# Fifteen turns of a two-block decoder kernel by block transposes and DRAM trips

## What was changed

Fifteen of the 26 turns go the second way: residual chunks 0 to 2 ahead of each FFN, q, f and y of both HGRN2 groups, and merged chunks 0 to 2. DVE transposes the blocks of the two token tiles into a unit (`half_blocks`), POOL stores it to one of two DRAM buffers and loads it (`half_trip`), ACT scales by the gain where there is one and copies (`operand_back`), DVE subtracts. POOL's trips, and ACT's and DVE's steps, are put at slots some 6 to 13 behind the transposes. The third chunk's wait at the start of a stage is split into one for each chunk. The HGRN2 scan starts three and two slots later, the band attention four, and its bias is loaded ahead of q and k. The last group's attention in `R2` starts one slot later. The forget gate's weights lie side by side, 32 wide, so two matmuls a row block do the work of three. The gate's steps of the last FFN pass start one (ACT's) slot earlier, the last down projection takes other banks first, and the tail works one token tile after the other. The core of the diff:

```diff
-        D1_BANKS, D1_TURN, D1_LAST = ..., [BK[0], BK[3], BK[0], BK[3]], [BK[0], BK[1], BK[0], BK[3]]
+        D1_BANKS, D1_TURN, D1_LAST = ..., [BK[0], BK[3], BK[0], BK[3]], [BK[1], BK[0], BK[1], BK[3]]
+        BY_BLOCK = [TN_RES1 + m for m in range(3)] + [TN_HG + n for n in range(6)] + [TN_MERGE + n for n in range(3)] + [TN_RES2 + n for n in range(3)]
-        OUT1 = (... + [(0, 6), (0, 7), (1, 6), (1, 7)]
+        OUT1 = (... + [(0, 6), (1, 6), (0, 7), (1, 7)]
-        OUT1_END = [14, 16, 24, 32]
+        OUT1_END = [15, 16, 24, 32]
+        RES1_X, RES1_AT = [15, 18, 24], [21, 25]
-        HG_AT = [18, 54]
-        AT_AT = [93, 137]
+        HG_AT, HG_Q = [21, 56], [15, 54]
+        AT_AT = [97, 141]
...
-            at = {"mix": 5, "turn_p": 3, "score": 1, "turn_qk": 0} if last else ...
+            begun = (2, 4, 6, 8) if last else (3, 5, 7, 9)
+            after = {"mix": 4, "turn_p": 2, "score": 0, "turn_qk": -1} if last else ...
...
 # tensor
-                        pe.matmul(o, fw_hi[:, kt, :], A_hi[:, kt, :], start=kt == 0, stop=False)
-                        pe.matmul(o, fw_lo[:, kt, :], A_hi[:, kt, :], start=False, stop=False)
-                        m = pe.matmul(o, fw_hi[:, kt, :], A_lo[:, kt, :], start=False, stop=kt == KT - 1)
+                        pe.matmul(o, fw[:, kt, :], A_hi[:, kt, :], start=kt == 0, stop=False)
+                        m = pe.matmul(o, fw[:, kt, :], A_lo[:, kt, :], start=False, stop=kt == KT - 1)
...
-                for m in range(NCH - 1):
-                    if p == OUT1_END[m] + 2:
-                        pe.wait_ge(res1_out, m + 1)
-                        pe.wait_ge(mixed_lo, FOX_H)
-                        turn(chunk_of_resid(m), TN_RES1 + m)
...
-                            pe.wait_ge(turn_dve, TN_RES1 + 3)
+                        if p in (0, 2, 4, 6):
+                            pe.wait_ge(turn_dve, TN_RES1 + p // 2 + 1)
...
-                    if kind in ("turn_q", "turn_f"):
-                        f = kind == "turn_f"
-                        pe.wait_ge(z2_out, 4 * g + 1 + f)
-                        turn(halves(stage_k if f else stage_q), TN_HG + 3 * g + f)
...
-                    if kind == "turn_y":
-                        pe.wait_ge(hg_normed, g + 1)
-                        turn(halves(Z[0]), TN_HG + 3 * g + 2)
...
-                    pe.wait_ge(down1_out, 4 * FFN1 - 1)
-                    pe.wait_ge(turn_dve, TN_DOWN1 + 3)
-                if p == 6:
-                    pe.wait_ge(turn_dve, TN_DOWN1 + 4)
+                    pe.wait_ge(down1_out, 4 * FFN1 - 2)
+                if p in (0, 2, 4, 6):
+                    pe.wait_ge(turn_dve, TN_DOWN1 + p // 2 + 1)
...
+            def last_downs():
+                H = NCH
+                pe.wait_ge(up2_lo, FFN2)
+                for q in range(H):
+                    gemm(R_END - 2, q, A_hi, A_lo, q % 2, D2_LAST[q // 2], q % 2 == 0, q % 2 == 1)
+                pe.wait_ge(down2_out, 4 * FFN2 - 3)
+                for t in range(TT):
+                    for q in range(H, 2 * NCH):
...
+                        if q % 2 == 1:
+                            m.then_inc(tile_done, 1)
...
 # scalar
+            def operand_back(n, src, hi, kt, g=None):
+                nth = BY_BLOCK.index(n)
+                act.wait_ge(half_back, 64 * (nth + 1))
+                if g is not None:
+                    for j in range(JT):
+                        v = src.rearrange("p (a j e) -> p j a e", a=4, j=JT)[:, j]
+                        m = act.activation(v, v, ACT.Copy, scale=gain[:, g + kt + j:g + kt + j + 1])
+                    chain.link(m)
+                act.activation(in_tokens(hi[:, kt:kt + JT, :]), from_quads(src), ACT.Copy).then_inc(turn_act, 1)
...
-                    if last and p == 2 * SPC - 1:
-                        gate_step(0, i)
+                    if last and p >= 2 * SPC - 2:
+                        gate_step(p - 2 * SPC + 2, i)
...
-                gate_step(q + 1, FFN1 - 1)
+                gate_step(q + 3, FFN1 - 1)
...
-                        act.activation(unit(14), turn_ps, ACT.Sigmoid).then_inc(turn_act, 1)
+                        act.activation(as_quads(unit(14)), from_quads(hg_t), ACT.Sigmoid).then_inc(turn_act, 1)
...
 # vector
+            def operand_back(n, src, hi, lo, kt):
+                dve.wait_ge(turn_act, n + 1)
+                dve.tensor_tensor(in_tokens(lo[:, kt:kt + JT, :]), from_quads(src), f32(in_tokens(hi[:, kt:kt + JT, :])),
+                                  ALU.subtract).then_inc(turn_dve, 1)
+            def half_blocks(n, x, src, ready):
+                nth = BY_BLOCK.index(n)
+                dve.wait_ge(*ready)
+                if nth:
+                    dve.wait_ge(half_sent, 16 * nth)
+                for t in range(TT):
+                    m = dve.transpose(block_columns(x, t), src(t).rearrange("p (j b q) -> p b j q", j=JT, b=4))
+                m.then_inc(half_block, 1)
...
+                    if last and p == 2 * SPC - 1:
+                        gate_step(2, i)
...
-                if q == 4:
+                if q == 3:
                     dve.wait_ge(turn_act, TN_VALUE + 1)
...
-                if q == 5:
+                if q == 4:
                     dve.wait_ge(turn_dve, TN_VALUE + 1)
                     dve.tensor_tensor(u_T, u_T, g_T, ALU.mult).then_inc(product, 1)
+                if q == 5:
                     gated_low(FFN1 - 1, B_hi, B_lo)
...
+                    if p == b + 33:
+                        half_blocks(tn_hg(g, 2), y_x[g], lambda t: Z[0][:, t * CW:(t + 1) * CW], (hg_normed, g + 1))
+                    if p == b + 43:
+                        operand_back(tn_hg(g, 2), y_t[g], B_hi, B_lo, g * JT)
+                    for k in range(2):
+                        if p == SPC * (4 * g + k + 1) + 1:
+                            u = (stage_q, stage_k)[k]
+                            half_blocks(tn_hg(g, k), hg_x, lambda t: u[:, t * CW:(t + 1) * CW], (z2_out, 4 * g + k + 1))
...
+            gain_chunk(0)
+            gain_chunk(1)
+            add_tile(0, 2)
+            add_tile(0, 3)
+            gain_tile(0)
+            finish_tile(0)
+            add_tile(1, 2)
+            gain_tile(1)
+            add_tile(1, 3)
+            finish_tile(1)
...
 # gpsimd
+            def half_send(n, x):
+                nth = BY_BLOCK.index(n)
+                pool.wait_ge(half_block, nth + 1)
+                if nth > 1:
+                    pool.wait_ge(half_back, 64 * (nth - 1))
+                pool.dma_start((half_rows, turn_rows)[nth % 2], x).then_inc(half_sent, 16)
+            def half_bring(n, dst, free):
+                nth = BY_BLOCK.index(n)
+                pool.wait_ge(half_sent, 16 * (nth + 1))
+                pool.wait_ge(*free)
+                for b in range(4):
+                    pool.dma_start(dst[32 * b:32 * (b + 1), :].rearrange("p (a e) -> p a e", a=4),
+                                   (half_by_quad, rows_by_quad)[nth % 2][b]).then_inc(half_back, 16)
...
+            half_trip(tn_hg(0, 0), hg_x, hg_t, (gated, FFN1))
+            half_trip(tn_hg(0, 1), hg_x, hg_t, (turn_dve, tn_hg(0, 0) + 1))
+            half_trip(tn_hg(1, 0), hg_x, hg_t, (turn_act, tn_hg(0, 1) + 1))
+            half_send(tn_hg(1, 1), hg_x)
+            head_root(0)
+            half_bring(tn_hg(1, 1), hg_t, (turn_dve, tn_hg(1, 0) + 1))
+            half_trip(tn_hg(0, 2), y_x[0], y_t[0], (hg_mixed, 1))
...
-            norm(4)
+            for t in range(TT):
+                pool.wait_ge(sums, 4 + t + 1)
+                pool.tensor_tensor(rstd[:, t:t + 1], ssum[:, t:t + 1], nothalf[:, 0:1], ALU.pow).then_inc(last_rstd, 1)
```

More of the change, by code:

```diff
@@ L780, in _ @@
                 n, s = divmod(p, SPC)
-                if p == 2 + SPC * n and n:
-                    pe.wait_ge(merged_out, n)
-                    turn(halves(stage_q), TN_MERGE + n - 1)
                 if p == 0:
@@ L841, in _ @@
                 pe.wait_ge(down2_out, 4 * i - 1)
-            downs2(R_END - 2, 0, FFN2, (A_hi, A_lo), D2_LAST)
+            def last_downs():
[6 more added lines that the diff above has]
+                    for q in range(H, 2 * NCH):
+                        if t == 0:
+                            pe.wait_ge(w_lo_ready, RING * (R_END - 2) + q + 1)
+                        o, ts = acc[:, D2_LAST[q // 2][t], :], slice(t * P, (t + 1) * P)
+                        for kk in range(SLOT_K):
+                            wh, wl = (w[:, q % RING, kk * CW:(kk + 1) * CW] for w in (w_hi, w_lo))
+                            kt, last = q % 2 * SLOT_K + kk, q % 2 == 1 and kk == SLOT_K - 1
+                            pe.matmul(o, A_hi[:, kt, ts], wh, start=q % 2 == 0 and kk == 0, stop=False)
+                            pe.matmul(o, A_hi[:, kt, ts], wl, start=False, stop=False)
+                            m = pe.matmul(o, A_lo[:, kt, ts], wh, start=False, stop=last)
+                        if q % 2 == 1:
+                            m.then_inc(tile_done, 1)
```

(10 more changed lines are left out.)

308 lines of the change are left out of this document (189 added, 119 removed).

## The program it belongs to

```python
def first_block(x, ...):
    a = rms_norm(x, mix_norm[0])
    q, k, v, f_logit = split(a @ w_in)             # 16 heads of 128; q, k normed per head
    cum = cumsum(log_sigmoid(f_logit + b_f))       # the decay of the attention
    s = q @ k.T * scale + (cum[:, None] - cum[None, :])
    h = x + causal_softmax(s) @ v @ w_out
    up = rms_norm(h, ffn_norm[0]) @ w_up           # 2 x 5632 columns
    y = conv_b + causal_conv_3_taps(up)
    gate, val = split(y)
    return h + (silu(gate) * val) @ w_down

def second_block(x, ...):
    z = rms_norm(x, norm_mix_w) @ w_in             # 11264 columns
    hq, hf, hi, hg, aq, ak, av, gates = split(z)
    g = lb + (1 - lb) * sigmoid(hf); kk = 1 - g; q = silu(hq) * 128 ** -0.5
    y_a = rms_norm(hgrn2_scan(q, kk, hi, log(g)), hg_norm_w) * silu(hg)
    y_b = chunk_band_attention(aq, ak, av, rel_bias)
    merged = sigmoid(gate_a) * (y_a @ w_branch_a) + sigmoid(gate_b) * (y_b @ w_branch_b)
    h = x + merged @ w_out
    h = h + square(relu(rms_norm(h, norm_mlp_w) @ w_up)) @ w_down
    return rms_norm(h, norm_final_w)
```

## Where the time went without the edit

| | |
|---|---|
| median of three runs | 2572.66 us (2571.8 to 2572.88) |
| profiled execution | 2572.82 us, span 2570.6 us |
| PE matmul busy | 2545.2 us, 99% of the span |
| PE weight loads busy | 2114.7 us, 82% |
| DVE busy | 1628.3 us, 63% |
| ACT busy | 1274.0 us, 50% |
| POOL busy | 173.9 us, 7% |
| mean granted TensorE clock | 0.998 |
| DMA | 530.04 MB, 206 GB/s over the span |

### Its profile

One profiled execution on the slowest core, in us unless ns is written; L12 is line 12 of the kernel. 1 busy time (PEld: TensorE's weight loads), 2 busy tenths in 40 slices (PEclk: granted clock), 3 DMA queues, 4 the chain that ended last, 5 costly groups with the idle time before them and its releaser, 6 DMA issues.

```text
span 2570.6 us, 32628 instructions
## 1 busy us (share of the span) xinstructions
PE 2545.2 (99%) x11604; PEld 2114.7 (82%) x11604; DVE 1628.3 (63%) x1812; ACT 1274.0 (50%) x1609; POOL 173.9 (7%) x289
## 2 busy tenths in 40 slices
PE   8999999999999999999999999999999999999998
PEld 7888888888888888878888888888888888888886
DVE  5666655766666666666677555455565666666665
ACT  5555554655555555554343645454444444444444
POOL 0111100100000000000001000000010000000000
PEclk9999999999999999999999999999999999999999
DMA  7877756877777777755556666665677777777775
GB/s 227 257 204 220 204 170 203 241 225 225 226 223 227 223 223 228 207 170 174 157 151 188 209 194 184 181 191 185 187 238 212 222 211 221 213 219 217 215 219 156
DMA packets 264773, 530.04 MB, mean 206 GB/s; under 512 B 20747, under 2 KB 22131, under 8 KB 264563
## 3 DMA queue, kind: packets, MB, share of 16 engines
q1 hardware_dynamic: 243488, 469.82, 60.7%
q0 software_dynamic: 17152, 54.54, 7.7%
q10 hardware_dynamic: 4051, 4.59, 0.5%
HBM read 501.07 MB, written 27.81 MB: 206 GB/s over the span
## 4 chain that ended last, share of the span: by engine, by line
PE 97%; DVE 1%; DMA 1%; ACT 1%; issue 0%; POOL 0%; ACTq 0%; POOLq 0%; SPq 0%
PE acc L449 31%; PE acc L451 31%; PE acc L450 31%; PE acc L704 1%; PE acc L462 1%; PE acc L557 1%; PE acc L564 0%; DMA scratch<-qk_rows 0%; DVE w_lo L1323 0%; PE acc L579 0%; DVE scratch L1533 0%; DMA raw<-in_w 0%; ACT w_hi L855 0%; PE acc L580 0%; PE acc L741 0%
## 5 line engine op out<-in xcount | busy, mean ns | idle before, releaser
L1323 DVE TENSOR_TENSOR w_lo<-raw,w_hi 128x1024 fp32r<-128x1024 f32 x887 | 1080.4, 1222 | 813.8 <-ACT w_hi L855 811.1
L855 ACT ACTIVATE w_hi<-raw 128x1024 fp32r<-128x1024 f32 x887 | 938.6, 1060 | 1060.3 <-PE acc L451 1001.0
L449 PE MATMUL acc<-w_hi,A_hi 128*128 128x512 f32 x1948 | 769.1, 395 | 0.8 <-issue 0.8
L451 PE MATMUL acc<-w_hi,A_lo 128*128 128x512 f32 x1948 | 758.7, 389 | 0.0
L450 PE MATMUL acc<-w_lo,A_hi 128*128 128x512 f32 x1948 | 758.7, 389 | 0.0
L451 PEld LDWEIGHTS acc<-w_hi,A_lo 128*128 128x128 f32 x1948 | 365.7, 188 | 76.9
L449 PEld LDWEIGHTS acc<-w_hi,A_hi 128*128 128x128 f32 x1948 | 365.9, 188 | 75.8 <-issue 1.4
L450 PEld LDWEIGHTS acc<-w_lo,A_hi 128*128 128x128 f32 x1948 | 365.9, 188 | 73.8
L449 PE MATMUL acc<-w_hi,B_hi 128*128 128x512 f32 x800 | 313.9, 392 | 3.1 <-issue 3.1
L451 PE MATMUL acc<-w_hi,B_lo 128*128 128x512 f32 x800 | 312.1, 390 | 0.0
L450 PE MATMUL acc<-w_lo,B_hi 128*128 128x512 f32 x800 | 311.8, 390 | 0.0
(11 more groups left out here) (184 smaller groups left out, 1240.2 us busy)
## 6 DMA issues: line engine op xcount, KB each, us to landing
raw<-in_up SPq DMA_DIRECT2D x304, 512.0 KB, 4.2
raw<-in_w SPq DMA_DIRECT2D x271, 512.0 KB, 4.1
raw<-in_down SPq DMA_DIRECT2D x216, 512.0 KB, 4.6
raw<-in_wo SPq DMA_DIRECT2D x64, 512.0 KB, 3.9
up_rows<-scratch POOLq DMA_DIRECT2D x21, 512.0 KB, 5.1
scratch<-up_rows POOLq DMA_DIRECT2D x84, 128.0 KB, 5.1
raw<-in_wa SPq DMA_DIRECT2D x16, 512.0 KB, 4.9
raw<-in_wb SPq DMA_DIRECT2D x16, 512.0 KB, 4.7
```

Source lines behind the costliest of these rows:

```text
L449: pe.matmul(o, hi[:, kt, ts], wh, start=first and kk == 0, stop=False)
L451: m = pe.matmul(o, lo[:, kt, ts], wh, start=False, stop=last and kk == SLOT_K - 1)
L855: act.activation(w_hi[:, q % RING, :], raw[:, q % RING, :], ACT.Copy).then_inc(w_hi_ready, 1)
L1323: dve.tensor_tensor(w_lo[:, q % RING, :], raw[:, q % RING, :], f32(w_hi[:, q % RING, :]), ALU.subtract).then_inc(w_lo_ready, 1)
```

## Forecast, written ahead of the run

PE, busy 99% of the span, was taken as the bound. 13.1 + 1.9 + 1.84 + 3.9 + 0.96 - 0.5 + 3.3 = 24.5 us off the median of 2572.66 gave 2548.2 us, range 2544.5 to 2556.

## On the chip

Run time went down by 0.88%.

The changed kernel takes 2550.02 us (median of four runs, 2548.89 to 2552.38) against 2572.77 for the kernel before: a ratio of 0.9912 with an interval of 0.9895 to 0.9929, some 22.7 us faster. The forecast was 2548.2 with a range of 2544.5 to 2556.0. The profiled execution is the longest of the four, 2552.38 us for a span of 2550.6, so the profile shows 20.1 us of gain in the span (its first big matmul, that is one with 512 columns, starts at 7.69 us, 0.8 later than before).

What follows compares the result with a forecast made beforehand.

Steps and rivals of the forecast that it cites:

- the likeliest case: Whole kernel: all terms together give 2548.2 us, own range 2544.8 to 2552.5, chance 0.72.
- tail: Behind PE's last matmul: finishing token tile 0 while PE does tile 1 gains 3.3 us, between 1.5 and 4.8.
- the two level waits: Sign in HGRN2: PE waits at the first level of each group, both under 1 us.
- fifteen turns: Residual, merged and HGRN2 transposes taken off PE: 0.87 us each, 13.1 us gained, replacement work costing nothing.
- forget gate: Forget gate's 48 narrow matmuls become 32: 1.9 us off PE.
- last group's first score: PE's wait for q and k at 308.79: scores one slot later in the output projection save all 1.84 us.
- first FFN's end and the third chunk: Wait before last down projection shrinks to 1.1 us at full clock, gain 3.9; third turned chunk's wait goes, 0.96.
- HGRN2: HGRN2 part: each group waits 0.5 us (0.1 to 2.4) for its forget input's trip; 0.5 us lost against before.
- second attention and its loads: Band attention four slots later, bias loaded ahead of q and k: same order of waits, so no cost.
- Nothing behind a landing: Sign at the trips: ACT stands up to 3 us on some landings, with no PE gap behind.
- trips too long: Rival: late landings hold weights back, eight PE stops of 4.96 us, 15 us slower, 2588 us; slower had chance 0.05.
- The rival in which the waits come back: First FFN's end gains only 1.1 us instead of 3.9, HGRN2 loses 4.1 instead of 0.5: 2554.6 us, chance 0.19.

Runs made afterwards that it cites:

- the second profile: Profile of the changed kernel run once more with nothing changed, as the mark for other runs: 2549.55 us (five runs).
- the run with the slots moved: Changed kernel with last root on ACT and DVE, plus HGRN2's second q one slot earlier and first band attention group one slot later: 2551.04 us.

## Looking back

### Why the prediction was right, and where it was not

The direction, the range and the likeliest case held. That the number came so near (22.7 us of the 24.5) is partly luck: the tail alone missed by 3.0 us, and what the other terms gave above the forecast (1.0 to 1.3) and below it (1.1 to 1.8) nearly cancels. Two of the signs failed: from the last matmul to the end it is 12.9 us where under 10 was given, and in the first profile one of the two level waits is over 1 us. Between the first and the last big matmul the changed kernel's profile is 20.6 us shorter than that of before, the second profile 21.4; the prediction's sum without its tail is 21.2. The steps, in its own order, with the profile's measure (a wait of 0.3 us ahead of the second FFN's last projection, in the first profile alone, is the rest):

| step | forecast us | measured us |
|---|---|---|
| fifteen turns | 13.1 | 13.6 (0.91 each, measured on six) |
| forget gate | 1.9 | 2.0 |
| last group's first score | 1.84 | 1.84 |
| first FFN's end and the third chunk | 3.9 + 0.96 | 5.3 to 5.6 |
| HGRN2 | -0.5 | -0.8 to -1.0 |
| second attention and its loads | 0 | -0.8 to -1.3 |
| tail | 3.3 | 0.3 |

- *The turns* were right. Their price by the beat was 0.04 us low. By instruction times alone the change would have been a loss of 5.7 us; the runs show 0.91 us a turn won on the path. The Trainium skill, VectorE: DVE Perf Modes, section Rules for kernel authors, gives 128x128 transposes to TensorE; with PE at 99% of the span the measurement goes the other way.
- *The last group's first score* has no wait in the changed kernel, as forecast. In one later run (the one with y's trip moved) 0.61 us of it was back, at 307.79, so its cover is thin.
- *Nothing behind a landing*: right of the nine trips into the output and up projections, with no PE gap at any of them. But the margin I gave, 21 us for a trip, was 18.6 where it could be measured: the copies behind a landing were counted, the other steps of ACT and DVE in the same slots were not. The rival "trips too long" was nearer than its 0.05 said. That its 2588 us agrees with the 2588.57 of the trips made that long is luck: it had eight stops of 4.96 us each, and there were six of 4.3 on average, with low clock behind four of them. The hold that it feared, of POOL's issues behind a busy DVE, did not come: in the changed kernel POOL's 92 loads from `turn_rows` took 0.55 to 0.70 us to issue. No row shows DVE in a fast mode beside them, so the rule on starved descriptors that the prediction names was not put to the test, and its 2588 us did not follow from it.
- *The first FFN's end* was right in size for a reason that was partly wrong: a wait of 1.1 us was left for a B_lo that in fact came 1.0 us ahead of PE, and 1.1 us were put down to the banks, which were worth some 0.2 by then. By elimination the earlier chain and taps made the rest. The last projection has no wait, and what remains is a wait for an addition behind the taps.
- *HGRN2* lies within the bounds I gave to its waits (0.1 to 2.4 each: 0.3 and 1.2, or 0.5 and 0.85), and its second wait has the cause that was named: loads held until q is read. The rival in which the waits come back (4.1 us here) fell.
- *The second attention* is a step that failed: "the bias, loaded ahead of q and k, and the attention four slots later keep the order of waits they had, under the same matmuls: nothing". PE lost 0.8 to 1.3 us there. I counted the order of waits and not the bytes: the trip of y came into 16 us in which the bias, q and k were loaded already, the weights were late, and with that trip out of the way the wait was gone.
- *The tail* is the term that failed, and with it the only miss of size, 3.0 us: 3.3 forecast, 0.3 measured. I followed the data to the last store and took its landing for the end. On that way the gain is 3.8. The program ends when POOL has drained too, 7.6 us behind its last root before, and 9.15 after; before, it hid behind the stores to the tenth of a microsecond.

### What to carry to other kernels

An engine's closing drain is part of the path: look at the last instructions of every engine, not only at the last store, and let POOL's last work lie early. Moving transposes off a full PE pays their whole price as long as each landing comes before the other engines' slack is used up; count that slack with every step that stands behind the landing, and try it by doing the loads twice. Of transfers that are moved, count the bytes in the stretch that they come into, since weights on another queue pay for them.

### What the runs showed of the hardware that was not expected

- POOL's closing DRAIN took 8.4 to 13.8 us in these runs. It ended 7.6 to 9.2 us behind a last small operation; behind four load issues, in the four kernels without the roots on POOL, it took 13.2 to 13.8. The Trainium skill, VectorE: DVE Perf Modes, section The DRAIN you can't avoid, tells of drains of some 12 ns that every program has at its two ends, on all engines. SP's (7 ns) agrees; POOL's does not, nor do those of the other three engines (1.2 to 4.3 us), and the measurement decides.
- A weight slot of 512 KB came 5.5 us late to ACT while the DMA share was at 1.0, and PE did not notice; behind a second one 2.8 us late, thirteen microseconds on, PE lost 0.8.
- Stops of PE of 4.7 and 8.1 us were followed by a granted clock of 0.59 and 0.56 (the 1.2 GHz level for most of the window). The length of a stop alone does not say whether the clock falls: with the loads done twice it stayed at 1.00 behind stops of 2.7 and 2.8 us, and it fell to 0.50 behind one of 2.1 us in the attention (the run with the slots moved), where PE had lost 0.8 us some eight microseconds earlier. The wait of 1.06 us at 1303.89 in the changed kernel left it at 1.00 (1300 to 1305).
